# Splitting the second load of expert weights and asking for three quarters of it earlier

## The chip, the core and the metric

The kernel runs on one core of one Trainium2 chip. The metric is device time in microseconds (us): the median of three runs of the kernel before is 1817.69 us (1816.87 to 1818.8). The engines are TensorE (PE in the rows; PEld is its loading of weights), VectorE (DVE), ScalarE (ACT), GpSimd (POOL) and SyncE (SP). SP does no arithmetic: it waits for semaphores and issues DMAs, which 16 DMA engines carry out.

## The reference, cut to what matters

Two transformer blocks run one after the other on 256 tokens of width 1024, in float32. Block one is attention beside a recurrent mixer. Block two is a long convolution beside a differential attention, an output projection, and a mixture of 16 experts:

```
x = x + einsum('bsm,md->bsd', mix, w_out)        # block two's output projection, w_out_2
...
aff = softmax(h @ w_router); g, idx = top_k(aff.T, 32)     # each expert takes 32 of 256 tokens
def expert(xe, wg, wu, wd):
    return (silu(xe @ wg) * (xe @ wu)) @ wd      # wg, wu: 1024 x 2816, wd: 2816 x 1024
out = lax.map(expert, (xin, w_gate, w_up, w_down))
```

Three matrices of 11.5 MB for each of 16 experts, 553.6 MB in all, have to come from HBM. The activations are small beside them.

## The kernel before, in words

All on-chip data lies in one arena of 128 partitions. The expert weights are laid out as 24 "rows" to an expert: 8 of the gate matrix, 8 of the up matrix, 8 of the down matrix; a row is 2816 numbers in each partition, 1.44 MB. They pass through a ring of 18 row places, so that rows 0 to 17 of expert 0 can be asked for before any has been used; from row 18 on, a load waits until TensorE has used up the row in its place (semaphore `piece_used`).

The ring's places lie on memory that blocks one and two use for other things, so each of the first loads has to wait for the end of some piece of block two. `first_rows` cuts rows 0 to 17 into loads (first row, count), `first_order` says in which order SP issues them, and `first_waits` gives two semaphores and values for each. Row 4's place lies on one of the three buffers for block two's projection weights; the places of rows 5 to 7 do not.

All weight loads go through SP, which runs its list in order: an issue that waits holds up every later one. Around the change the list is: the first half of `w_out_2` (line 487, name `out2_0`), expert rows 0 to 3 (line 501), the second half of `w_out_2` (line 496, `out2_1`, called from line 510), rows 4 to 7, row 15, rows 8 to 11, row 17, row 12, rows 13 and 14, row 16, and then the ring.

On TensorE this is the attention of block two, written out as a loop over 8 units (lines 1362 logits, 1419 transposes of the probabilities, 1424 probabilities times values). Between transposes and product of each unit stands a piece of other work, `filler(n)`. For units 0 to 3 that is a projection (line 1282); from unit 4 on it is the output projection, `out2` (line 1372):

```
elif n == 4:
    pe.wait_ge(S["p2_evac"], N2)
    out2(0, 0, 4)          # half of w_out_2 named out2_0
elif n == 5:
    out2(2, 0, 4)          # the first use of out2_1: weights_in(pe, "out2_1")
    logits2(7)
```

The last product of the loop is the eighth rise of `o2_mm`; SP's load of rows 8 to 11 waits for that. The router (line 1453), the choice of tokens (lines 1482 to 1495), expert 0's gather (line 1511), products (line 1522) and down products (line 1572) follow.

Of the kernel before, what the change touches and what calls it, by code (L numbers as in the profile page):

```python
# [127 lines left out]
def program(nc, A, out):  # L128
    ctx = ExitStack()
    with ctx:  # L130
# [8 lines left out]
        def region(off, *shape):  # L139

            n = 1
            for s in shape:
                n *= s
            x = arena[:, off:off + n]
            if len(shape) == 2:
                x = x.rearrange("p (a b) -> p a b", a=shape[0])
            elif len(shape) == 3:
                x = x.rearrange("p (a b c) -> p a b c", a=shape[0], b=shape[1])
            elif len(shape) == 4:
                x = x.rearrange("p (a b c d) -> p a b c d", a=shape[0], b=shape[1], c=shape[2])  # L150
            return x
# [131 lines left out]
        def spot(pos):  # L283

            return home[pos % RINGF // FF] + pos % FF

        first_rows = ((0, 4), (4, 4), (8, 4), (12, 1), (13, 2), (15, 1), (16, 1), (17, 1))
        first_order = (0, 1, 5, 2, 7, 3, 4, 6)
        cuts = {0, 4, 8, 12, 16, 18}
        sizes = [n * FF for _, n in first_rows] + [FF, FF, 2 * FF, 2 * FF]  # L290
        while sum(sizes) < (24 * E - 8) * FF:
            row = sum(sizes) // FF
# [18 lines left out]
        def used_at(pos):  # L311

            return 1 + sum(m < pos for m in marks)
# [82 lines left out]
        blocks += [(f"at{i}", in_cols(A["w_in_2"], 1536 + 512 * i)) for i in (2, 0, 1)]  # L396
        blocks += [(f"out2_{i}", from_tiles(A["w_out_2"], 512 * i)) for i in range(2)]
        number = {name: n for n, (name, _) in enumerate(blocks)}

        def block_of(name):  # L400
# [9 lines left out]
        def load(pos, n):  # L410

            e, m, c = pos // (3 * MAT), pos % (3 * MAT) // MAT, pos % MAT
            return experts[m][e * P:e * P + P, c:c + n]
# [31 lines left out]
        V2_TILE, Q2_TILE, N2 = 12, 14, len(tiles2)  # L445
# [29 lines left out]
        @block.sync  # L475
        def _(sp):
            for a in range(TT):
                sp.dma_start(xres[:, a, :], A["x"][a * P:a * P + P, :]).then_inc(S[f"xin{a}"], 16)
            for n, (name, src) in enumerate(blocks[:-1]):
                if n >= NB:  # L480
                    count, value = released[blocks[n - NB][0]]
                    sp.wait_ge(count, value)
                if name[0:2] == "up":
                    dst = wb_up[(n + 1) % NB]
                else:
                    dst = wb[(n + 1) % NB][:, :, 0:src.shape[2]]
                sp.dma_start(dst, src).then_inc(wload[(n + 1) % NB], 16)
                if n == 1:
                    sp.dma_start(lowW, A["low_up"]).then_inc(S["more_params"], 16)
                    sp.dma_start(csq[:, 256:1346], A["c_square"][:, 256:1346]).then_inc(S["more_params"], 16)  # L490

            def second_out(n, name, src):

                count, value = released[blocks[n - NB][0]]
                sp.wait_ge(count, value)
                sp.dma_start(wb[(n + 1) % NB], src).then_inc(wload[(n + 1) % NB], 16)

            def expert_rows(n):

                pos, size = loads[n]  # L500
                sp.dma_start(region(spot(pos), size), load(pos, size)).then_inc(arrived[n % NA], 16)

            first_waits = (("m_tr", 2, "z_done", 2), ("p2_ready", N2, "m_tr", 2), ("o2_mm", 8, "o2_mm", 8), ("x2_mm", 3, "x2_mm", 3),
                           ("x2_mm", 5, "x2_mm", 5), ("p2_ready", N2, "m_tr", 2), ("x2_mm", 5, "sq_sum", 15), ("m2_tr", 2, "m2_tr", 2))
            for n in first_order:
                if n == 1:
                    second_out(len(blocks) - 1, *blocks[-1])
                one, value, other, value2 = first_waits[n]
                sp.wait_ge(S[one], value)
                sp.wait_ge(S[other], value2)  # L510
                expert_rows(n)
            for n in range(len(first_rows), len(loads)):
                sp.wait_ge(S["piece_used"], used_at(loads[n][0] + loads[n][1] - RINGF))
                expert_rows(n)
            for a in (1, 0):
                sp.wait_ge(S["out_right"], 3)
                sp.wait_ge(S["out_ready"], 2 if a else 3)
                sp.dma_start(out[a * P:a * P + P, :], XG[:, a, :]).then_inc(S["store"], 16)
            sp.wait_ge(S["store"], 32)
# [1775 lines left out]
```

## Time and profile before

| | |
|---|---|
| Median of three runs | 1817.69 us |
| Profiled execution, span from first to last instruction (the one time that the page gives of it) | 1816.2 us |
| TensorE busy | 1366.6 us, 75% |
| Queue of SP's and the other hardware DMAs | 620.02 MB, 81.5% of 16 engines |
| Bytes read from HBM, mean over the span | 346 GB/s |

The table is read with the 40 slices of the span beside it: TensorE is busy throughout in the first 13 slices, and the DMA engines in all but the first 11. So the kernel has two parts with different limits, and 75% is true of neither.

### The profile page before, as it was taken

Reading aid. Unit: us, or ns where it says so; the run is one execution under the profiler, and the core shown is the slowest. Engines: PE = TensorE matmul, PEld = TensorE weight load, DVE = VectorE, ACT = ScalarE, POOL = GpSimd, SP = SyncE. Lnnn points to the kernel's source line nnn. Section 1 sums busy time; section 2 is a strip of 40 time slices with the busy share of each in tenths; the row PEclk is TensorE's granted clock in tenths of the full one; section 3 lists DMA queues with packets and bytes.
Section 4 is the critical chain, followed back from the end, with each engine's and each line's share of the span. In section 5 each row is a group of like instructions: output and inputs, shape, how many; then the busy total and the mean of one; then the engine's idle time right before and its main releaser. Section 6 shows DMA issues by size and latency. Waiting matters only on the chain.

```text
span 1816.2 us, 22417 instructions
## 1 busy us (share of the span) xinstructions
PE 1366.6 (75%) x10428; PEld 750.6 (41%) x10428; DVE 437.0 (24%) x684; ACT 144.2 (8%) x317; POOL 36.8 (2%) x54
## 2 busy tenths in 40 slices
PE   9999999999999865757666575766666575766655
PEld 7888588848765322222222131332322222322211
DVE  3553333368654101010210101020210101021012
ACT  3200022032221000000000000000000000000001
POOL 1001010000000000000000000000000000000000
PEclk9999999999999878778687787868787777778788
DMA  7425372442499999999999999999999999999995
GB/s 252 140 95 160 98 251 94 147 139 93 145 379 414 434 431 427 434 430 427 437 429 431 429 432 432 427 432 435 427 434 428 432 435 427 430 431 432 435 424 249
DMA packets 54864, 629.34 MB, mean 347 GB/s; under 512 B 3562, under 2 KB 4757, under 8 KB 37364
## 3 DMA queue, kind: packets, MB, share of 16 engines
q1 hardware_dynamic: 51952, 620.02, 81.5%
q0 software_dynamic: 2400, 7.56, 1.5%
q8 instruction: 82, 1.34, 0.3%
q10 hardware_dynamic: 420, 0.34, 0.1%
q14 instruction: 10, 0.08, 0.0%
HBM read 626.79 MB, written 1.11 MB: 346 GB/s over the span
## 4 chain that ended last, share of the span: by engine, by line
PE 55%; DMA 29%; another core or an unknown queue 12%; DVE 3%; ACT 1%; issue 1%; POOL 0%; POOLq 0%; DVEq 0%; SPq 0%; ACTq 0%
DMA arena<-in_w_up 15%; PE psum L1522 14%; PE psum L912 12%; DMA arena<-in_w_gate 11%; PE psum L1572 7%; PE psum L1282 3%; PE psum L1511 3%; DMA arena<-in_w_down 3%; PE psum L1212 2%; PE psum L915 2%; PE psum L1533 1%; PE psum L1372 1%; DVE arena L2207 1%; PE psum L918 1%; PE psum L1186 1%
## 5 line engine op out<-in xcount | busy, mean ns | idle before, releaser
L1522 PE MATMUL psum<-arena 128*32 128x352 f32 x4096 | 423.9, 577 | 329.0 <-DMA arena<-in_w_up 203.3
L1522 PEld LDWEIGHTS psum<-arena 128*32 128x32 f32 x4096 | 150.3, 133 | 602.6 <-issue 243.8
L1572 PE MATMUL psum<-arena 128*32 128x512 f32 x1408 | 238.7, 754 | 48.2 <-DMA arena<-in_w_down 48.2
L912 PE MATMUL psum<-arena 128*128 128x256 f32 x976 | 222.1, 383 | 1.3 <-ACT arena L613 0.7
L912 PEld LDWEIGHTS psum<-arena 128*128 128x128 f32 x976 | 181.9, 190 | 29.9 <-issue 2.2
L2200 DVE TENSOR_SCALAR arena<-arena 128x704 f32<-128x704 f32 x16 | 8.4, 528 | 647.5 <-ACT arena L858 647.4
L1572 PEld LDWEIGHTS psum<-arena 128*32 128x32 f32 x1408 | 66.6, 130 | 206.7 <-issue 134.0
L2207 DVE TENSOR_TENSOR arena<-psum,arena 128x704 f32<-128x704 f32 x16 | 21.5, 1344 | 319.8 <-PE psum L1522 319.8
L1511 PE MATMUL psum<-arena 128*128 128x32 f32 x512 | 86.8, 341 | 0.8 <-DVE arena L2164 0.8
L1511 PEld LDWEIGHTS psum<-arena 128*128 128x128 f32 x512 | 86.2, 266 | 2.1 <-issue 1.1
L861 ACT ACTIVATE arena<-psum 128x1024 f32<-128x1024 f32 x15 | 15.4, 1024 | 778.5 <-PE psum L1572 778.5
L2201 DVE RECIPROCAL arena<-arena 128x704 f32<-128x704 f32 x16 | 72.9, 4554 | 0.6
L1533 PE MATMUL psum<-arena 128*128 128x512 f32 x128 | 58.8, 602 | 18.2 <-ACT arena L861 18.2
L1282 PE MATMUL psum<-arena 128*128 128x256 f32 (+1 forms) x352 | 72.1, 360 | 0.0
L1282 PEld LDWEIGHTS psum<-arena 128*128 128x128 f32 x352 | 61.2, 190 | 8.6 <-issue 1.3
L1533 PEld LDWEIGHTS psum<-arena 128*128 128x128 f32 x128 | 22.8, 189 | 55.7 <-issue 55.7
L858 ACT ACTIVATE arena<-psum 128x704 f32<-128x704 f32 x16 | 12.1, 757 | 391.0 <-PE psum L1522 372.7
L1562 PE MATMUL psum<-arena 128*128 128x128 f32 x32 | 7.3, 311 | 39.9 <-DVE arena L2208 39.9
L627 ACT ACTIVATE arena<-psum 128x256 f32<-128x256 f32 (+1 forms) x43 | 17.8, 414 | 172.1 <-PE psum L912 130.8
L1212 PE MATMUL psum<-arena 128*128 128x512 f32 x64 | 28.7, 599 | 0.0
L915 PE MATMUL psum<-arena 128*64 128x512 f32 x64 | 28.6, 599 | 0.0
L916 PE MATMUL psum<-arena 128*64 128x512 f32 x64 | 28.6, 600 | 0.0
(386 smaller groups left out, 952.2 us busy)
## 6 DMA issues: line engine op xcount, KB each, us to landing
arena<-in_w_gate SPq DMA_DIRECT2D x22, 5632.0 KB, 53.7
arena<-in_w_up SPq DMA_DIRECT2D x21, 5632.0 KB, 51.7
arena<-in_w_down SPq DMA_DIRECT2D x19, 5632.0 KB, 54.9
arena<-in_w_up SPq DMA_DIRECT2D x21, 2816.0 KB, 48.5
arena<-in_w_down SPq DMA_DIRECT2D x20, 2816.0 KB, 53.8
arena<-in_w_gate SPq DMA_DIRECT2D x20, 2816.0 KB, 50.2
arena<-in_w_in SPq DMA_DIRECT2D x24, 2048.0 KB, 8.6
arena<-in_w_down SPq DMA_DIRECT2D x11, 1408.0 KB, 49.2
```

The costliest lines, as they stand in the source:

```text
L912: last = mm(o, block_of(blk)[:, k, c * P:c * P + P], rhs[:, k, :], start=(k == 0), stop=(k == KC - 1))
L915: mm(psum[0:64, bank_of(j), :], keys, block_of("v1")[:, k, :], start=(k == 0), stop=(k == KC - 1))
L916: last = mm(psum[64:128, bank_of(j), :], keys, block_of("v2")[:, k, :], start=(k == 0), stop=(k == KC - 1))
L918: last = mm(psum[:, bank_of(j), :], hR[:, k, c * P:c * P + P], block_of(blk)[:, k, :], start=(k == 0), stop=(k == KC - 1))
L1212: last = mm(psum[:, i, :], MG[:, k, a * P:a * P + P], block_of(name)[:, k, :], start=(k == 0), stop=(k == KC - 1))
L1282: last = mm(psum[:, bank2_of(j), t0:t1], block_of(name)[:, k, c * P:c * P + P], h2T[:, k, t0:t1], start=(k == 0), stop=(k == KC - 1))
L1511: last = mm(psum[:, bank, (k - k0) * CAP:(k - k0) * CAP + CAP], x, ohot[:, a, :], start=(a == 0), stop=(a == 1))
L1522: last = mm(psum[32 * j:32 * j + CAP, b + n, 0:HALFQ], XC[:, k, :], region(o, HALFQ), start=(k == 0), stop=(k == KC - 1))
L1533: last = mm(psum[:, 4 + 2 * a + n, :], OC[:, a, :], YS[:, 1 - n, :], start=(e == 0), stop=(e == E - 1))
L1572: last = mm(psum[32 * g:32 * g + CAP, gate + 1 - n, :], HT[:, i, :], region(spot(pos), 512), start=(i < 4), stop=(i >= FPP - 4))
L2201: link(V.reciprocal(GE, GE))
L2207: link(V.tensor_tensor(hp, split(psum[:, up:up + 2, 0:HALFQ]), split(ge), ALU.mult))
```

## The change

Rows 4 to 7 were one load. They become two: row 4 with the old waits at the old place in SP's list, and rows 5 to 7 with the waits of rows 0 to 3 (`m_tr` and `z_done`), issued directly behind those, ahead of `out2_1`. The loads behind are counted up by one; their order and their waits stay.

```diff
-        first_rows = ((0, 4), (4, 4), (8, 4), (12, 1), (13, 2), (15, 1), (16, 1), (17, 1))
-        first_order = (0, 1, 5, 2, 7, 3, 4, 6)
+        first_rows = ((0, 4), (4, 1), (5, 3), (8, 4), (12, 1), (13, 2), (15, 1), (16, 1), (17, 1))
+        first_order = (0, 2, 1, 6, 3, 8, 4, 5, 7)
...
-            first_waits = (("m_tr", 2, "z_done", 2), ("p2_ready", N2, "m_tr", 2), ("o2_mm", 8, "o2_mm", 8), ...
+            first_waits = (("m_tr", 2, "z_done", 2), ("p2_ready", N2, "m_tr", 2), ("m_tr", 2, "z_done", 2), ("o2_mm", 8, "o2_mm", 8), ...
             for n in first_order:
                 if n == 1:
                     second_out(len(blocks) - 1, *blocks[-1])
```

SP's list at this place, the difference of the two kernels. `in_w_out` is a half of `w_out_2`; `in_w_gate` and `in_w_up` at line 501 are expert rows, 2816 numbers to a row:

```order
 L487 DMA arena<-in_w_out 128x8x512 [waits p2_ready]
 L501 DMA arena<-in_w_gate 128x11264 [waits z_done,m_tr]
+L501 DMA arena<-in_w_gate 128x8448 [waits z_done,m_tr]
 L496 DMA arena<-in_w_out 128x8x512 [waits p2_ready]
-L501 DMA arena<-in_w_gate 128x11264 [waits m_tr,p2_ready]
+L501 DMA arena<-in_w_gate 128x2816 [waits m_tr,p2_ready]
 L501 DMA arena<-in_w_up 128x2816 [waits m_tr,p2_ready]
 L501 DMA arena<-in_w_up 128x11264 [waits o2_mm]
```

Three rows of weights now stand ahead of the second half of `w_out_2`, and one is left behind it.

TensorE's list at the place where it takes up that half, from the transposes of unit 5 to those of unit 6. `wload1` is the semaphore on which `out2_1` arrives:

```order
780 L1419 MATMUL psum<-arena 128x128 [waits l2_turned,l2_prob]
781 L1419 MATMUL psum<-arena 128x128
782 L1372 MATMUL psum<-arena 128x512 [waits wload1]
783 L1372 MATMUL psum<-arena 128x512 x3
784 L1362 MATMUL psum<-arena 128x256 [waits l2_neg]
785 L1362 MATMUL psum<-arena 128x256
786 L1424 MATMUL psum<-arena 128x128 [waits l2_turned]
787 L1424 MATMUL psum<-arena 128x128
788 L1419 MATMUL psum<-arena 128x128 [waits l2_turned,l2_prob]
```

Nothing moved here: these rows stand under the same numbers in both kernels. On TensorE only expert 0's product with row 5 changes, which now waits for a load of its own. VectorE, ScalarE and GpSimd have the same lists as before.

## Rows read from the trace of the kernel before

**Rows 1.** The page's 40 slices of the span: busy share of the DMA engines in tenths.
```profile
DMA  7425372442499999999999999999999999999995
```

**Rows 2.** Stretches: length, busy PE, PEld, DVE, ACT, POOL, clock, DMA share, GB/s.
```profile
508.60:512.00 3.40, 3.40 (x20) 2.65 (x18) 1.52 (x6) 1.48 (x5) 0.00 (x0) 1.00 0.00 0
513.00:517.00 4.00, 3.88 (x22) 3.14 (x20) 2.03 (x6) 1.48 (x5) 0.00 (x0) 1.00 1.03 391
557.00:1800.00 1243.00, 806.07 (x6175) 328.76 (x6175) 168.26 (x206) 27.67 (x33) 4.44 (x2) 0.79 1.00 429
```

**Rows 3.** SP in order of time: start, length, line, what it issues.
```profile
493.27 0.35 SPq L501 DMA_DIRECT2D arena<-in_w_gate  x1
511.03 0.37 SPq L496 DMA_DIRECT2D arena<-in_w_out  x1
515.94 0.34 SPq L501 DMA_DIRECT2D arena<-in_w_gate  x1
516.38 0.38 SPq L501 DMA_DIRECT2D arena<-in_w_up  x1
532.60 0.33 SPq L501 DMA_DIRECT2D arena<-in_w_up  x1
547.23 0.33 SPq L501 DMA_DIRECT2D arena<-in_w_up  x1
553.91 0.33 SPq L501 DMA_DIRECT2D arena<-in_w_up  x1
```

**Rows 4.** The same seven issues, a window for each: KB, us from issue to landing.
```profile
arena<-in_w_gate SPq DMA_DIRECT2D x1, 5632.0 KB, 16.7
...
arena<-in_w_out SPq DMA_DIRECT2D x1, 2048.0 KB, 7.8
...
arena<-in_w_gate SPq DMA_DIRECT2D x1, 5632.0 KB, 16.8
...
arena<-in_w_up SPq DMA_DIRECT2D x1, 1408.0 KB, 20.0
...
arena<-in_w_up SPq DMA_DIRECT2D x1, 5632.0 KB, 17.8
...
arena<-in_w_up SPq DMA_DIRECT2D x1, 1408.0 KB, 9.9
...
arena<-in_w_up SPq DMA_DIRECT2D x1, 2816.0 KB, 12.2
```

**Rows 5.** TensorE in order of time, units 5 to 7, idle time in brackets.
```profile
521.99 0.44 PE L1419 MATMUL psum<-arena 128*128 128x128 f32 x2
522.27 3.60 PE L1372 MATMUL psum<-arena 128*128 128x512 f32 x8
525.80 0.70 PE L1362 MATMUL psum<-arena 64*128 64x256 f32 x4
...
530.78 0.44 PE L1419 MATMUL psum<-arena 128*128 128x128 f32 x2 [0.39 <-DVE arena L2063]
...
531.91 0.61 PE L1424 MATMUL psum<-arena 128*128 128x128 f32 x4
```

**Rows 6.** TensorE in experts 0 and 1: idle times, and one block at two clocks.
```profile
587.43 0.44 PE L1562 MATMUL psum<-arena 128*128 128x128 f32 x2 [2.48 <-DVE arena L2208]
...
606.29 3.67 PE L1533 MATMUL psum<-arena 128*128 128x512 f32 x8 [1.21 <-ACT arena L861]
...
617.67 2.57 PE L1522 MATMUL psum<-arena 128*32 128x352 f32 x32 [0.47 <-DMA arena<-in_w_gate]
624.37 4.92 PE L1522 MATMUL psum<-arena 128*32 128x352 f32 x32 [4.13 <-DMA arena<-in_w_up]
```

**Rows 7.** Stretches with a fall of TensorE's clock, columns as in rows 2.
```profile
586.00:600.00 14.00, 12.56 (x86) 7.90 (x90) 3.13 (x8) 0.00 (x0) 0.00 (x0) 0.76 1.03 445
590.00:596.00 6.00, 6.00 (x31) 3.87 (x32) 1.36 (x5) 0.00 (x0) 0.00 (x0) 0.50 1.09 469
668.00:678.00 10.00, 6.92 (x44) 2.03 (x44) 0.00 (x0) 0.00 (x0) 0.00 (x0) 0.83 1.00 430
```

More of the change, by code:

```diff
@@ L501, in expert_rows @@
                 sp.dma_start(region(spot(pos), size), load(pos, size)).then_inc(arrived[n % NA], 16)
-            first_waits = (("m_tr", 2, "z_done", 2), ("p2_ready", N2, "m_tr", 2), ("o2_mm", 8, "o2_mm", 8), ("x2_mm", 3, "x2_mm", 3),
+            first_waits = (("m_tr", 2, "z_done", 2), ("p2_ready", N2, "m_tr", 2), ("m_tr", 2, "z_done", 2), ("o2_mm", 8, "o2_mm", 8), ("x2_mm", 3, "x2_mm", 3),
                            ("x2_mm", 5, "x2_mm", 5), ("p2_ready", N2, "m_tr", 2), ("x2_mm", 5, "sq_sum", 15), ("m2_tr", 2, "m2_tr", 2))
```

## The prediction

> **What bounds the kernel now.** I read the page's 40 slices first, then the chain that ended last, then SP's issues in order of time with what each DMA took to land, then TensorE's timeline beside them. In the slices the DMA engines are loosely used up to about 500 us and full from then on [rows 1]. From 557 to 1800 us they are busy all the time, at 429 GB/s [rows 2], and the chain changes between landings of expert weights and the matmuls that they release. So from some instant near 500 us the end is fixed: it lies as many bytes at 429 GB/s behind that instant as are then left. A gain must start that unbroken stream earlier, and a delay of it shows in full at the end. The question is which event starts it.
>
> The landings say it: issue time [rows 3] plus the time to landing [rows 4]. Rows 0 to 3 are issued at 493.27 and land at 510.0. Then the engines are idle, 3.4 us of share 0.00 up to 512.0 [rows 2]. `out2_1` is issued at 511.03 and lands at 518.8; rows 4 to 7 land at 532.7 and row 15 at 536.4, in the order of issue and without a gap. Rows 8 to 11 are issued only at 532.60, directly behind TensorE's last product of the attention loop, which starts at 531.91 and takes 0.61 [rows 5]. They land at 550.4, 17.8 us after their issue. Rows 0 to 3, of the same size, needed 16.7 with the engines idle. So only 1.1 us of work was still queued that held them up: the stream hangs on this issue, and through it on TensorE, which between 521.99 and 532.5 is idle for 0.39 us in all [rows 5].
>
> **What the change does to the queue.** The idle stretch behind rows 0 to 3 is filled: 8448 numbers in 128 partitions are 4.33 MB, at 429 GB/s 10.1 us. Nothing pays for the issue itself (about 0.35 us of SP, which then waits for 511.03 anyway). But the engines are now at work when `out2_1` is asked for at 511.03, and it queues behind: 510.0 + 10.1 = 520.1, and 2.10 MB more at the 391 GB/s that it shows between 513 and 517 [rows 2] are 5.4 us: landing at 525.4 instead of 518.8.
>
> TensorE takes that half of `w_out_2` up at 522.27 [rows 5]. Before, it had been there for 3.5 us, so no wait stood in the trace. Now TensorE waits 3.1 us there. For the bounds: most engines were through with rows 0 to 3 by 508.6, where the share is 0.00; counted from there the landing is at 524.1 and the wait 1.8. Rows 4 to 7 took 13.9 us in the queue behind `out2_1`, 415 GB/s; at that rate the wait is 3.5. I take 3.1, since a landing is that of the last engine. Queued behind the waiting matmuls stand the logits of unit 7, and from them come its softmax (ending with VectorE just before 530.78) and the last product [rows 5]. TensorE does nothing else meanwhile, as it works in order, so the wait passes whole into `o2_mm` 8 and into the issue of rows 8 to 11.
>
> **The clock behind the wait.** TensorE then is idle from 522.43 to 525.4, 3.0 us. Two idle times of the trace lie near: 2.48 us before 587.43, behind which the granted clock is 0.50 between 590 and 596; and 1.21 us before 606.29, behind which eight matmuls of 128x512 take 3.67 us, as the eight at 522.27 did with 3.60 at the full 2.4 GHz [rows 5 to 7]. The wait here is longer than the one that brought the clock down to 1.2 GHz, so I expect the fall. Its price: the same 32 matmuls take 2.57 us at the full clock and 4.92 at half [rows 6], so each us at half clock loses 0.48. Between 668 and 678 the mean clock of 0.83 makes 3.4 us at half; between 586 and 600 the 0.76 makes 6.7 [rows 7]. That is 1.6 us or 3.2. I take 1.6 and keep 3.2 as the bound: in the longer stretch gathers with 32 columns came first, in the shorter one matmuls in one dense block, and here 3.6 us of dense matmuls of 512 columns follow [rows 5].
>
> **What the stream gives back.** With the wait the engines run dry before rows 8 to 11. Row 4 and row 15, 1.44 MB or 3.4 us each, land at 528.8 and 532.1; rows 8 to 11 are issued at 532.60 + 3.1 + 1.6 = 537.3. The 3.4 us of idle time before 512 have moved here and grown. Issued to idle engines, the load lands 16.7 us later instead of 17.8: 1.1 us come back. But the next tight place takes most of that again: rows 13 and 14, issued at 553.91, land at 566.1, 9.0 us behind row 12 (547.23 + 9.9 = 557.1), where 2.88 MB at 429 GB/s are 6.7. So this load came late already, its issue too hangs on TensorE (`x2_mm` 5), and it moves by the full 4.7 us. The bounds are 0 and 1.1 given back; I take 0.3, near the later of the two places.
>
> The smaller edits cost nothing: row 4 alone lands at 528.8, and expert 0's products come only behind the router; TensorE's one more wait, for row 5, meets a load that landed at 520. The issues behind keep their order.
>
> **Sum.** 3.1 + 1.6 - 0.3 = +4.4 us on the profiled execution's span of 1816.2, which makes 1820.6. The median of the runs lies 1.5 us above that span; with it, 1822.1. From the bounds: 1.8 + 1.6 - 1.1 = +2.3 to 3.5 + 3.2 = +6.7, or 1820.0 to 1824.4.
>
> **Rivals.** First, the wait comes and the clock stays up. For it: 1.21 us left the clock alone, and how much idle time it takes between that and 2.48 these rows don't say; if the wait is 1.8, it is open. Then 3.1 - 0.3 = +2.8, 1820.5.
>
> Second, `out2_1` doesn't land later, because the engines don't serve the queue in the order of issue, or share it among what is queued. Then TensorE doesn't wait, the idle time moves from before 512 to before 533, rows 8 to 11 start at most 1.1 us earlier, and the end is 0 to 1.1 us earlier: 1817.2. Against it stand the landings at 518.8, 532.7 and 536.4, in the order of issue, each a full transfer behind the last. The Trainium skill ("DMA: Bandwidth & Descriptors", section "Queues, rings and completion order") says that on each engine descriptors are consumed in ring order, though a later one may finish its write before an earlier one. The first half is what this trace shows; the second would need an overtaking by 4 MB, of which no row shows anything.
>
> Third, the filled gap is gained to the end: the stream as a whole lies 3.4 us earlier, at 1814.3, faster than now. The Trainium skill ("Perfetto Trace Analysis", section "Optimization Strategy") would have one look for the gaps on the engine that is most contended and make what they wait for start sooner, and this is such a gap on the DMA engines. It would decide if the issue at 532.60 came while more than 3.4 us were still queued. The 1.1 us of rows 4 speak against it: the DMA engines are not yet the limit at 510, the loads' issues are.
>
> That the change might not do what it says I leave out: the order of SP's list shows it, and the new issue waits for nothing that rows 0 to 3 have not waited for.
>
> **Chances.** Wait and fall of the clock, my forecast: 0.63. Wait alone: 0.23. No wait: 0.07. The gap gained: 0.04. More than the forecast's bounds, from a clock that stays down longer or a second wait: 0.03. The range from 1819.0 to 1824.4 leaves out about 0.15. A difference of 0.2%, 3.6 us, is about what a measurement of this kernel can tell from none. Slower by more than that: some 0.85 of the forecast, and the last case, 0.57. Within it: the rest of the forecast, nearly all of the wait alone, and no wait, 0.39. Faster: 0.04.
>
> **What would show it.** In the changed kernel's trace: an idle time of about 3 us on TensorE before the matmuls of line 1372 near 522 to 526, ended by `w_out_2`, with that DMA taking about 14 us from issue to landing instead of 7.8; a granted clock of 0.5 for some us between 524 and 533; SP's issue of rows 8 to 11 at 537 instead of 532.60; the DMA engines idle for 5 to 6 us before about 538; expert 0's first products at line 1522 later by the same 4 to 5 us; and the same 429 GB/s from 560 on. I am wrong if `out2_1` lands before 522.3, if TensorE waits but the loop's last product is not later, or if the issue of rows 8 to 11 moves and the end does not.

## The result, and the profile after

The changed kernel takes 1821.99 us (median of 11 runs, 1821.42 to 1823.82), the kernel before in the same session 1817.85 (11 runs). The ratio is 1.0024, its 95% interval 1.0016 to 1.0031: slower by 4.1 us. The profiled execution has a span of 1819.8 us, 3.6 more than before.

SP's issues of the changed kernel in order of time; the issue of rows 5 to 7 is the second row, that of rows 8 to 11 the fifth, that of rows 13 and 14 the last:

```profile
493.32 0.82 SPq L501 DMA_DIRECT2D arena<-in_w_gate  x2
...
493.77 0.38 SPq L501 DMA_DIRECT2D arena<-in_w_gate  x1
...
511.09 0.38 SPq L496 DMA_DIRECT2D arena<-in_w_out  x1
516.00 0.33 SPq L501 DMA_DIRECT2D arena<-in_w_gate  x1
...
538.05 0.33 SPq L501 DMA_DIRECT2D arena<-in_w_up  x1
...
559.36 0.33 SPq L501 DMA_DIRECT2D arena<-in_w_up  x1
```

What they took to land: rows 0 to 3, rows 5 to 7, the second half of `w_out_2`, row 4, row 15, rows 8 to 11, row 12, rows 13 and 14 (KB, us from issue to landing):

```profile
arena<-in_w_gate SPq DMA_DIRECT2D x1, 5632.0 KB, 16.4
...
arena<-in_w_gate SPq DMA_DIRECT2D x1, 4224.0 KB, 26.8
...
arena<-in_w_out SPq DMA_DIRECT2D x1, 2048.0 KB, 14.8
...
arena<-in_w_gate SPq DMA_DIRECT2D x1, 1408.0 KB, 13.3
...
arena<-in_w_up SPq DMA_DIRECT2D x1, 1408.0 KB, 16.2
...
arena<-in_w_up SPq DMA_DIRECT2D x1, 5632.0 KB, 17.7
...
arena<-in_w_up SPq DMA_DIRECT2D x1, 1408.0 KB, 9.9
...
arena<-in_w_up SPq DMA_DIRECT2D x1, 2816.0 KB, 10.3
```

The half of `w_out_2` was there 7.8 us after its issue before [rows 4] and takes 14.8 now: it lands at 525.9, after the moved rows, which land at 520.6. TensorE at that place, in order of time (idle time in brackets):

```profile
522.05 0.44 PE L1419 MATMUL psum<-arena 128*128 128x128 f32 x2
525.92 5.40 PE L1372 MATMUL psum<-arena 128*128 128x512 f32 x8 [3.43 <-DMA arena<-in_w_out]
531.24 0.70 PE L1362 MATMUL psum<-arena 64*128 64x256 f32 x4
...
536.23 0.44 PE L1419 MATMUL psum<-arena 128*128 128x128 f32 x2 [0.40 <-DVE arena L2063]
```

Where [rows 5] had no gap, there are 3.43 us ended by `w_out_2`, and the eight matmuls behind take 5.40 us instead of 3.60. Stretches of the changed kernel (columns as in [rows 2]):

```profile
508.60:512.00 3.40, 3.40 (x20) 2.70 (x18) 1.57 (x6) 1.48 (x5) 0.00 (x0) 1.00 0.88 373
...
527.00:530.00 3.00, 3.00 (x5) 1.19 (x4) 0.00 (x0) 0.00 (x0) 0.00 (x0) 0.50 1.02 428
...
520.00:530.00 10.00, 6.57 (x19) 3.09 (x18) 3.88 (x11) 1.09 (x4) 0.00 (x0) 0.84 1.05 421
...
532.60:538.00 5.40, 5.00 (x21) 2.89 (x20) 4.15 (x11) 2.21 (x6) 1.01 (x1) 1.00 0.00 0
...
557.00:1800.00 1243.00, 804.78 (x6205) 332.44 (x6206) 170.99 (x220) 28.94 (x37) 4.96 (x3) 0.79 1.00 429
```

The idle stretch of the DMA engines near 510 is filled (share 0.88 where it was 0.00), and a longer one stands before 538, until rows 8 to 11 are asked for. The granted clock is 0.50 between 527 and 530. From 557 on the stream is as it was, 429 GB/s. In the chain that ended last, before and after, the last wait for expert weights ends 3.5 us later, and the rest of the end is the same:

```profile
1752.24 48.74 DMA arena<-in_w_down
1800.98 0.04 issue
1801.03 3.14 PE psum L1572 x12
```

```profile
1755.74 48.76 DMA arena<-in_w_down
1804.50 0.04 issue
1804.54 3.14 PE psum L1572 x12
```

### The profile page after: what moved, and what is told of

Same layout as the page of the kernel before. It is cut to its first block, busy times and chain, and to the rows that moved or that the text cites. A ratio compares the mean times of both kernels' runs of the same rounds, so it can differ in the third digit from the quotient of the medians.

```text
span 1819.8 us, 22419 instructions
## 1 busy us (share of the span) xinstructions
PE 1363.5 (75%) x10428; PEld 749.3 (41%) x10428; DVE 437.0 (24%) x684; ACT 144.4 (8%) x317; POOL 36.9 (2%) x54
## 4 chain that ended last, share of the span: by engine, by line
PE 52%; DMA 35%; another core or an unknown queue 8%; DVE 3%; ACT 1%; issue 0%; POOL 0%; POOLq 0%; DVEq 0%; SPq 0%; ACTq 0%
DMA arena<-in_w_up 26%; PE psum L912 12%; PE psum L1522 10%; PE psum L1572 8%; DMA arena<-in_w_down 5%; PE psum L1511 4%; PE psum L1282 3%; DMA arena<-in_w_gate 3%; PE psum L1212 2%; PE psum L915 2%; DVE arena L2207 1%; PE psum L1533 1%; PE psum L1372 1%; DMA arena<-in_w_out 1%; PE psum L918 1%
## 5 line engine op out<-in xcount | busy, mean ns | idle before, releaser
L1522 PE MATMUL psum<-arena 128*32 128x352 f32 x4096 | 419.6, 573 | 331.2 <-DMA arena<-in_w_up 203.1
L627 ACT ACTIVATE arena<-psum 128x256 f32<-128x256 f32 (+1 forms) x43 | 17.8, 415 | 172.0 <-PE psum L912 130.8
```

Source lines behind the costliest of these rows:

```text
L1522: last = mm(psum[32 * j:32 * j + CAP, b + n, 0:HALFQ], XC[:, k, :], region(o, HALFQ), start=(k == 0), stop=(k == KC - 1))
```

## The experiments

The theory: the change delays TensorE at one place, and with it the issues that TensorE releases; the moved bytes themselves do not matter. Its rivals: the moved loads cost or gain something of their own. All times below are medians; "before" is the kernel before in runs on the same chip.

**The wait taken away, the moved loads kept.** Unit 5 takes its filler from the first half of `w_out_2`, which has long landed by then, so that the second half is asked for one unit later.

```diff
                 elif n == 5:
-                    out2(2, 0, 4)
+                    out2(1, 0, 4)
                     logits2(7)
                 elif n == 6:
-                    out2(1, 0, 3)
+                    out2(2, 0, 3)
                 else:
-                    out2(1, 3, 4)
+                    out2(2, 3, 4)
```

> The changed kernel, with the fillers of units 5 to 7 in another order: unit 5 takes its output product from the first half of w_out_2, units 6 and 7 take theirs from the second half, so that TensorE asks for the second half near 527 us instead of 522. The same work in all. Theory A (the whole loss is TensorE's wait for the second half of w_out_2 and the slower clock behind it): that half lands at about 525.9, before it is asked for; no wait, no half clock near 527, SP's rows 8 to 11 at 532.6, and the end 0 to 2 us earlier than the kernel before, 1816 to 1818. Rival B (the loss comes from the loads themselves: the idle stretch of the DMA engines moved behind row 15, or rows 8 to 11 come later whatever TensorE does): slower by 3 to 4 us as the change, about 1821.5.

Measured: 1816.79 against 1817.95, ratio 0.9994 (0.9985 to 1.0002). The half lands as late as in the changed kernel, 14.5 us after its issue (at 525.7), but nobody waits: TensorE takes it up at 527.32 without idle time, the granted clock is 1.00 from 520 to 533, and rows 8 to 11 are issued at 532.73.

```profile
527.32 2.74 PE L1372 MATMUL psum<-arena 128*128 128x512 f32 x6
```

```profile
532.73 0.33 SPq L501 DMA_DIRECT2D arena<-in_w_up  x1
```

The whole loss is gone while the loads are the same, so the loss is TensorE's. The same edit on the kernel before is the control:

> The kernel before with the other order of the fillers alone, as a control for the run that had it with the moved loads (1816.79). Theory A: no wait stood there, so nothing changes: 1817.9 within 0.5, and the 1.2 us of that run belong to the moved loads. Rival: the order of the fillers itself gives the 1.2 us: 1816.8.

Measured: 1818.19 against 1817.99, ratio 1.0001 (0.9992 to 1.0010). The order of the fillers alone does nothing that can be measured.

**The delay alone, the loads as before.** The kernel before, with work on TensorE that nothing needs.

```diff
                 elif n == 5:
+                    for _ in range(24):
+                        mm(psum[:, 2, 0:P], ident, ident, start=True, stop=True)
                     out2(2, 0, 4)
```

> The kernel before, its loads unchanged, with 24 matmuls of 128x128 on TensorE ahead of the product of unit 5: 48 instructions of 0.115 us, 5.5 us of work that nothing needs. Theory A (what the change does is to delay TensorE at this place; the moved loads neither gain nor lose): rows 8 to 11 issued at 538.1, the end 3.6 to 4.2 us later, 1821.6 to 1822.2, as the changed kernel within 0.5. Rival B (the moved loads cost the stream something of their own): clearly below the changed kernel. Rival C (the moved loads gain something that the wait hides): clearly above it, 1823 or more.

Measured: 1822.62 against 1817.99, ratio 1.0024 (1.0015 to 1.0034), the same ratio as the change. TensorE in its trace:

```profile
522.26 5.52 PE L1396 MATMUL psum<-arena 128*128 128x128 f32 x48
527.62 3.60 PE L1372 MATMUL psum<-arena 128*128 128x512 f32 x8
```

With rows 8 to 11 issued at 537.95, this kernel has the change's delay without its loads, and the same loss: +4.6 us for 5.35 of delay, where the change has +4.1 for 5.45. The time is 0.4 above the range that theory A gave. A difference of half a us is inside the intervals, so a small gain of the moved loads themselves is not ruled out.

**The clock taken out of the wait.** The changed kernel, with such work in place of the idle time, first too much of it:

> The changed kernel, with 28 matmuls of 128x128 put on TensorE ahead of its wait for the second half of w_out_2; they write a bank that the next product starts anew, so nothing else changes. They take about 3.0 us of the wait's 3.4. Theory A with its two parts: the wait stays, but TensorE isn't idle, so the clock stays at 1.00 and the eight matmuls behind take 3.6 us instead of 5.4: SP's rows 8 to 11 at 536.2 instead of 538.05, and the end 0 to 1.8 us earlier than the changed kernel, 1820.2 to 1822. Rival (the clock falls for another reason, or what it costs is hidden): as the changed kernel, 1822, or with the matmuls adding to the wait, 1825.

Measured: 1822.70 against 1817.95, ratio 1.0027 (1.0017 to 1.0036). The expectation missed: each `mm` is two instructions of 0.115 us, so the 28 took 6.42 us and not 3.0, longer than the wait. The run is of use all the same, as one more known delay (rows 8 to 11 at 538.77, 6.17 late, +4.75). Then with 14:

> As the kernel with 28 matmuls of 128x128 ahead of the wait, with 14: those 28 took 6.4 us there, longer than the wait, so 14 take about 3.2 of its 3.4 us. Theory A: TensorE waits only some 0.3 us more, the clock stays at 1.00, the eight matmuls behind take 3.6 us; SP's rows 8 to 11 at 536.2 instead of 538.05 in the changed kernel, 3.6 later than before. With the 1.3 to 1.9 us that the runs so far gave back behind it, +1.7 to +2.3 on the kernel before: 1819.6 to 1820.3, some 1.8 below the changed kernel. Rival (the clock's fall costs nothing at the end): 1822, as the changed kernel.

Measured: 1820.66 against 1817.99, ratio 1.0015 (1.0006 to 1.0024), 1.3 us below the changed kernel's 1821.99. In its trace TensorE goes from the added work to the matmuls with almost no gap, at the full clock:

```profile
522.30 3.29 PE L1396 MATMUL psum<-arena 128*128 128x128 f32 x28
525.71 3.70 PE L1372 MATMUL psum<-arena 128*128 128x512 f32 x8
```

```profile
526.00:530.00 4.00, 4.00 (x13) 1.48 (x12) 0.00 (x0) 0.00 (x0) 0.00 (x0) 1.00 1.02 427
```

Rows 8 to 11 are issued at 536.15, 1.9 earlier than in the changed kernel: 0.2 because the half of `w_out_2` was there that much earlier, 1.7 because the eight matmuls take 3.70 us and not 5.40. So the fall of the clock is a part of its own, 1.7 us at this place. The end is 1.3 lower, 0.4 above the range that theory A gave; these are two medians that were not taken side by side, and the intervals of their ratios overlap (1.0006 to 1.0024 here, 1.0016 to 1.0031 for the change), so at the end the clock's share is likely but not shown clear of noise.

**The move in smaller doses.** One row, and two, in place of three (the edit for one row, against the changed kernel; the list of waits is cut to match).

```diff
-        first_rows = ((0, 4), (4, 1), (5, 3), (8, 4), ...
-        first_order = (0, 2, 1, 6, 3, 8, 4, 5, 7)
+        first_rows = ((0, 4), (4, 1), (5, 1), (6, 2), (8, 4), ...
+        first_order = (0, 2, 1, 3, 7, 4, 9, 5, 6, 8)
```

> The changed kernel, but row 5 alone is asked for behind rows 0 to 3; row 4 and then rows 6 and 7 stand behind the second half of w_out_2. Row 5 is 1.44 MB, 3.4 us at 429 GB/s, as long as the idle stretch. Theory A: the second half lands at 509.9 + 3.4 + 5.4 = 518.7, as before, so no wait on TensorE; the queue is empty 3.4 us earlier before rows 8 to 11, which land 0 to 1.1 us earlier: 0 to 2 us faster than before, 1816 to 1818. Rival B (moved loads cost what they move, about 1.2 us to a row): +1.2, 1819. Rival C (a gap that is filled is gained): -3.4, 1814.4.

Measured: 1816.42 against 1817.95, ratio 0.9992 (0.9983 to 1.0000).

> Rows 5 and 6 asked for behind rows 0 to 3, rows 4 and 7 behind the second half of w_out_2. With one row that half landed at 520.8; a row more is 3.4 us: about 524.1, asked for at 522.3. Theory A: TensorE waits 1 to 2 us, less than the 2.48 behind which the clock fell, so the clock stays; rows 8 to 11 at 533.6 to 534.6; the end 1.5 us lower by what is given back: -0.5 to +0.5 on the kernel before, 1817.4 to 1818.4. Rival (the loss grows evenly with the rows moved): between the 1816.4 of one row and the 1822 of three, 1819.2.

Measured: 1817.57 against 1817.99, ratio 0.9997 (0.9988 to 1.0006). The half of `w_out_2` takes longer with each row:

```profile
arena<-in_w_out SPq DMA_DIRECT2D x1, 2048.0 KB, 9.6
```

```profile
arena<-in_w_out SPq DMA_DIRECT2D x1, 2048.0 KB, 11.3
```

With one row (first fence) it lands at 520.8, 2.1 us later than expected but still in time, with two at 522.5, 1.6 earlier than expected, with three at 525.9. TensorE wants it at 522.3. With two rows it is almost in time: rows 8 to 11 are issued at 532.97, 0.4 late. The loss is not 1.2 us to a row: it starts where the half lands after it is wanted.

**The split without the move.**

```diff
-        first_order = (0, 2, 1, 6, 3, 8, 4, 5, 7)
+        first_order = (0, 1, 2, 6, 3, 8, 4, 5, 7)
```

> The changed kernel's two loads, but rows 5 to 7 stand behind row 4, where rows 4 to 7 stood before: the split without the move. Theory A: the second half of w_out_2 is again served first and lands at 518.9; no wait; as before within 0.5 us, 1817.9. Rival D (one load more costs: an issue more on SP, another count of the semaphores, a wait more on TensorE at row 5): 1 us or more slower.

Measured: 1817.64 against 1817.95, ratio 0.9999 (0.9990 to 1.0008). One load more costs nothing that shows.

**The same idea without a wait.** If bytes moved ahead of 532 us are worth nothing because the next issue hangs on TensorE, that should hold for bytes that harm nobody too.

```diff
-        first_rows = ((0, 4), (4, 4), (8, 4), (12, 1), ...
-        first_order = (0, 1, 5, 2, 7, 3, 4, 6)
+        first_rows = ((0, 4), (4, 4), (8, 3), (11, 1), (12, 1), ...
+        first_order = (3, 0, 1, 6, 2, 8, 4, 5, 7)
...
-            first_waits = (..., ("o2_mm", 8, "o2_mm", 8), ("x2_mm", 3, "x2_mm", 3),
+            first_waits = (..., ("o2_mm", 8, "o2_mm", 8), ("p2_ready", 12, "p2_ready", 12), ("x2_mm", 3, "x2_mm", 3),
```

> The kernel before, with row 11 alone taken out of rows 8 to 11 and asked for ahead of rows 0 to 3, in the stretch near 490 us where the DMA engines are idle; its place in the ring is free by then. The second half of w_out_2 stays where it was, so TensorE has no new wait; 3.4 us of transfers go from behind 532 to before 494. Theory A (each of the first loads hangs on an issue that TensorE releases, one behind the other: after rows 8 to 11 it is rows 13 and 14, issued at 554.0, which take 10.2 us on idle engines): the loads land up to 3.4 us earlier until row 12, and rows 13 and 14 at 564.2 as with one row moved: 1816.4, 1.5 faster than before. Rival C (bytes moved ahead of 532 are gained in full once TensorE doesn't wait): -3.4, 1814.5.

Measured: 1816.43 against 1818.07, ratio 0.9992 (0.9983 to 1.0001). As with one row moved. The load of rows 13 and 14 in this kernel:

```profile
553.88 0.33 SPq L501 DMA_DIRECT2D arena<-in_w_up  x1
```

```profile
arena<-in_w_up SPq DMA_DIRECT2D x1, 2816.0 KB, 10.3
```

Of the 3.4 us of transfers moved out of the way, 1.6 are gained, and the landing at 564.2 is the expected one: this issue is the next that TensorE releases, and it takes 10.3 us. It took 12.2 before [rows 4], 1.9 more, about the size of the gain. With rows 5 to 7 moved and nobody waiting, with one row and with two, it took 10.2 or 10.3 as well. The bytes that SP's queue has moved say where the lead is lost: what it had moved by 540 us before, it has moved 3.7 us earlier in this kernel, but what it had moved by 560 us only 0.8 us earlier.

**The half of `w_out_2` on another queue.** SP's call of `second_out` is taken out, and ScalarE asks for that half at the same point.

```diff
+                if n == 3:
+                    count, value = released[blocks[len(blocks) - 1 - NB][0]]
+                    act.wait_ge(count, value)
+                    act.dma_start(wb[len(blocks) % NB], blocks[-1][1]).then_inc(wload[len(blocks) % NB], 16)
```

> The changed kernel, but the second half of w_out_2 is asked for by ScalarE, on ScalarE's own DMA queue, at the same point (p2_ready 21, about 511 us) instead of by SP. The same bytes, the same engines. Theory A (the half is late because it stands in SP's queue behind rows 5 to 7): on its own queue the engines change between the two queues, so that it lands earlier than 525.9. If they share evenly by bytes, 511.5 + 2 x 5.2 = about 522: a wait under 1 us, no fall of the clock, the end as with the unhindered moved rows, 1816.4 to 1817.5. If they alternate one packet of 2 KB with one of 33 KB, little is gained: 525, and 1821.5. Rival B (the engines' bytes alone decide, whatever the queue): lands at 525.9, 1822.

Measured: 1829.40 against 1818.07, ratio 1.0066 (1.0052 to 1.0080). None of the three expectations: it lands later than in SP's queue, at 532.4.

```profile
arena<-in_w_out ACTq DMA_DIRECT2D x1, 2048.0 KB, 21.3
```

```profile
532.48 5.65 PE L1374 MATMUL psum<-arena 128*128 128x512 f32 x8 [9.92 <-DMA arena<-in_w_out]
```

Between 514 and 529 us the engines served both queues, SP's (q1) and ScalarE's (q10; packets, MB, share of the 16 engines):

```profile
q1 hardware_dynamic: 355, 4.61, 72.4%
q10 hardware_dynamic: 689, 1.41, 24.5%
```

SP's queue moved 4.61 MB in 355 packets there and ScalarE's 1.41 MB in 689. Row 4 and row 15, issued after this half, landed before it, at 524.9 and 529.1. So the queue does matter, but the half is better off standing behind rows 5 to 7 in SP's queue than beside them in its own. As a delay it fits the theory: rows 8 to 11 at 544.87.

Put together, the issue of rows 8 to 11 (532.60 before) against the end:

| | issue of rows 8 to 11, later by us | time, against before |
|---|---|---|
| row 11 early | 0.0 | -1.6 |
| rows 5 to 7 moved, nobody waits | 0.1 | -1.2 |
| one row moved | 0.1 | -1.5 |
| two rows moved | 0.4 | -0.4 |
| three rows moved, wait at full clock | 3.55 | +2.7 |
| no row moved, TensorE delayed | 5.35 | +4.6 |
| **the change** | 5.45 | +4.1 |
| three rows moved, TensorE delayed more | 6.17 | +4.75 |
| half of `w_out_2` on ScalarE's queue | 12.27 | +11.3 |

In these nine kernels the end follows the delay less 0.7 to 1.7 us, whatever was moved. The two controls that neither move loads ahead nor delay TensorE stand at no delay and -0.3 and +0.2. One row moved, or row 11 early, is the best, 0.08% under the kernel before. Their intervals reach up to 1.0000 and 1.0001 against it: they lie clear of the changed kernel's interval, but against the kernel before the gain is at the edge of what is measured. So the theory holds in that the moved loads cost nothing; that they gain 1.2 to 1.6 us where nobody waits is likely and not clear of noise.

## Why the prediction was right, and which term was not

**The bound.** Right: the stream of expert weights runs at the same 429 GB/s from 557 on, and its delay is still there at the end. By landings, the 3.5 us at the end of the chain are those at rows 13 and 14, which land at 569.7 instead of 566.1.

**The wait.** Right in place and cause, 0.55 short: TensorE goes on 3.65 us later (525.92 against 522.27), not 3.1. The half of `w_out_2` took 5.3 us behind the moved rows, 5.4 were reckoned. It was rows 5 to 7 that landed 10.8 us behind rows 0 to 3 where 10.1 was reckoned.

**The clock.** Right: it fell, for about 3.2 us ((1 - 0.84) of 10 us, over 0.5), and the eight matmuls lost 1.8 us where 1.6 was reckoned. In the run at full clock these matmuls were 1.7 us shorter, and the issue came that much earlier.

**What the stream gives back.** This is the term that was wrong in size: 0.3 was reckoned, and by the medians it is 1.3 (4.1 at the end for 5.45 at the issue). I put 1.1 us at rows 8 to 11 and let the next tight place take nearly all of it back. Rows 13 and 14 landed 9.0 us behind row 12 before, and I read that as a late issue, to engines that had run out of work. They had not. The three us behind that issue, in the kernel before and in the changed one (columns as in [rows 2]):

```profile
553.90:556.90 3.00, 2.99 (x28) 2.87 (x27) 2.25 (x11) 0.68 (x3) 0.56 (x1) 1.00 1.06 436
```

```profile
559.35:562.35 3.00, 2.98 (x28) 2.87 (x27) 2.25 (x11) 0.68 (x3) 0.56 (x1) 1.00 0.89 312
```

Before, the engines went on at 436 GB/s: by the trace's DMA packets, 2.1 us of earlier work stood queued on the average engine. In the changed kernel they fell to 312, with 0.7 us queued. That row 12 lands 3.2 us behind the issue in both (at 557.1 and 562.6) hides this, since a landing is that of the last engine. The twelve kernels part in the same way. The nine that move rows ahead or delay TensorE have 0.2 to 0.7 us queued at this issue, and the load takes 9.7 to 11.0 us to land. The three that do neither have 1.8 to 2.1 queued, and it takes 11.6 to 13.4 (12.2 before, 11.6 with the split alone, 13.4 with the fillers exchanged alone). So before, this load waited for queued work, and the change spared it about 1.4 us of the 1.9 by which it landed sooner. The rest lies in the last engines and is not settled.

At rows 8 to 11 the landings say that nothing came back: 17.7 us from issue to landing with the engines idle, 17.8 before with work queued. For the average engine the forecast was right there: their packets end 9.5 us after the issue on average, and 10.8 before. Counted in bytes moved by SP's queue, the delay of 5.45 is 4.1 us at these rows, 4.8 behind rows 13 and 14, and 5.1 from 580 us on. So bytes show the 1.1 given back and most of it taken again, as forecast, and the last engines, on which the landings and the end hang, lost less than the average one. Why they did is not shown: the traces do not name a packet's engine.

**The sum.** 3.65 + 1.8 - 1.9 = 3.55, the 3.6 of the spans. To agree so closely is partly luck, since these are two single executions, and the eleven runs of the kernel before lie between 1816.87 and 1819.19 us. On record a run takes some 2.0 us more than its span; by that estimate the profiled execution of the kernel before was 0.4 us slower than the median of its runs, which is why the spans differ by 3.6 and the medians by 4.1. The forecast had 4.4, from a wait 0.55 too short, a clock loss 0.2 too small, and 1.0 too little given back (by the medians). That it came within 0.3 of the medians is partly luck too: these errors offset one another.

**The rivals.** The wait without the fall of the clock: the trace has the fall, and the run that takes it out issues rows 8 to 11 1.9 us earlier and ends 1.3 us lower, the latter within overlapping intervals. A half that isn't late: it landed behind the moved rows, and on a queue of its own it came later still. The gap gained to the end: where nobody waits, 1.2 to 1.6 us of the 3.4 or more show at the end and no more. The rest is lost at the issues of rows 8 to 11 and of rows 13 and 14, which stayed where TensorE releases them.

## What to carry to other kernels

A gap on the busiest resource is worth filling only as far as the next transfer is asked for early enough to use the time; find the chain of issues first, and what releases each. Before a bulk load is moved ahead in a queue, look at every small transfer that it is moved past, when that lands and when it is wanted: here 3.5 us of slack bore one row, two rows all but (0.4 us late), and not three. A wait on TensorE can cost more than its length, through the clock of the matmuls behind it: here 1.8 us on top of 3.65. And a landing is that of the last DMA engine; whether the engines had run dry at an issue is read from their rate behind it.

## What the runs showed of the hardware

A small transfer on a second queue did not overtake a large one on the first: 2 MB in packets of 2 KB took 21.3 us beside 11 to 33 KB packets on SP's queue, against 14.8 when it stood behind 4.3 MB of them in the same queue. And one load of 2.9 MB took 9.7 to 11.0 us from issue to landing with 0.2 to 0.7 us of work queued on the average engine at its issue, and 11.6 to 13.4 with 1.8 to 2.1; the landing of the load ahead of it, 3.2 us behind the issue in the kernel before and in the changed one, did not show the difference.
